# Eight of 22 row pairs by seven products in the first half of either down product, with activation sums on GpSimd

**Trace summary.** One profiled execution on the slowest core, in us unless ns is written; L12 is line 12 of the kernel. 1 busy time (PEld: TensorE's weight loads), 2 busy tenths in 40 slices (PEclk: granted clock), 3 DMA queues, 4 the chain that ended last, 5 costly groups with the idle time before them and its releaser, 6 DMA issues.

```text
span 2431.3 us, 32326 instructions
## 1 busy us (share of the span) xinstructions
PE 2410.6 (99%) x10933; PEld 1998.5 (82%) x10933; DVE 1840.5 (76%) x2219; ACT 1336.8 (55%) x1613; POOL 440.0 (18%) x867
## 2 busy tenths in 40 slices
PE   8999999999999999999999999999999999999998
PEld 7888888888888888888888888888888888888886
DVE  6999999987566456677676464465689999998885
ACT  6555555554555556657575444444655555555553
POOL 5211212201222003223242020010112121121000
PEclk9999999999999999999999999999999999999999
DMA  7777767767778765555665677676667777676665
GB/s 243 213 215 214 221 207 218 213 208 223 226 240 257 199 188 157 170 160 159 170 183 159 200 208 195 211 238 191 209 207 220 211 215 217 208 223 211 197 204 193
DMA packets 306063, 498.53 MB, mean 205 GB/s; under 512 B 28460, under 2 KB 102320, under 8 KB 305200
## 3 DMA queue, kind: packets, MB, share of 16 engines
q1 hardware_dynamic: 282336, 457.85, 62.7%
q0 software_dynamic: 23344, 38.95, 5.0%
q10 hardware_dynamic: 288, 0.52, 0.1%
HBM read 471.39 MB, written 8.52 MB: 197 GB/s over the span
## 4 chain that ended last, share of the span: by engine, by line
PE 92%; POOL 2%; DMA 2%; DVE 2%; SPq 1%; issue 1%; ACT 0%; DVEq 0%; POOLq 0%; ACTq 0%
PE acc L770 40%; PE acc L858 39%; PE mix L858 9%; POOL mkh L733 1%; DMA sq<-mk_scratch 1%; POOL mkh L730 1%; PE acc L795 1%; DMA post_a<-n_ffn_post 1%; SPq L438 0%; SPq L472 0%; PE mix L1082 0%; DVE wlo L1971 0%; PE acc L813 0%; PE mix L831 0%; PE mix L1128 0%
## 5 line engine op out<-in xcount | busy, mean ns | idle before, releaser
L1289 ACT ACTIVATE whi<-raw 128x1024 fp32r<-128x1024 f32 x860 | 902.3, 1056 | 972.4 <-PE acc L770 480.0
L1823 DVE TENSOR_TENSOR wlo<-raw,whi 128x1024 fp32r<-128x1024 f32 x568 | 687.3, 1228 | 322.8 <-ACT whi L1289 312.2
L1971 DVE TENSOR_TENSOR wlo<-raw,whi 128x2048 fp32r<-128x2048 f32 x146 | 333.6, 2285 | 54.1 <-ACT whi L1289 54.1
L770 PE MATMUL acc<-whi,u_hi 128*128 128x512 f32 x896 | 356.9, 398 | 0.0
L770 PE MATMUL acc<-whi,u_lo 128*128 128x512 f32 x896 | 349.4, 390 | 0.0
L770 PE MATMUL acc<-wlo,u_hi 128*128 128x512 f32 x896 | 349.1, 390 | 0.0
L387 POOL DMA_DIRECT2D nat<-nat x416 | 203.5, 498 | 791.9 <-DVE nat L2058 649.0
L858 PE MATMUL acc<-whi,x_hi 128*128 128x512 f32 x860 | 334.7, 389 | 0.3 <-DVE nat L1926 0.3
L858 PE MATMUL acc<-wlo,x_hi 128*128 128x512 f32 x860 | 334.6, 389 | 0.0
L858 PE MATMUL acc<-whi,x_lo 128*128 128x512 f32 x860 | 334.6, 389 | 0.0
L770 PEld LDWEIGHTS acc<-whi,u_lo 128*128 128x128 f32 x896 | 168.2, 188 | 35.8
(11 more groups left out here) (476 smaller groups left out, 3848.7 us busy)
## 6 DMA issues: line engine op xcount, KB each, us to landing
raw<-w_ffn_gu SPq DMA_DIRECT2D x352, 512.0 KB
raw<-w_ffn_down SPq DMA_DIRECT2D x176, 512.0 KB
raw<-w_in SPq DMA_DIRECT2D x224, 256.0 KB
raw<-w_in SPq DMA_DIRECT2D x96, 512.0 KB
raw<-w_mem_kv SPq DMA_DIRECT2D x32, 512.0 KB
raw<-w_out SPq DMA_DIRECT2D x32, 512.0 KB
nat<-nat POOLq DMA_DIRECT2D x416, 32.0 KB, 3.5
raw<-w_in SPq DMA_DIRECT2D x64, 128.0 KB
```

Of the source, the lines that this page charges most:

```text
L770: ins = nc.tensor.matmul(acc[:, par, t, :], x[:, k0 + k, cols], w[:, k, :], start=first and k == 0 and m == 0, stop=last and k == UK - 1 a ...
L1289: act(whi[:, l % RING], raw[:, l], ACT.Copy).then_inc(hi_ready, 1)
L1823: tt(wlo[:, l], raw[:, l], whi[:, l % RING].bitcast(fp32), ALU.subtract).then_inc(lo_ready, 1)
L1971: tt(wlo[:, g:g + 2], raw[:, g:g + 2], whi[:, g % RING:g % RING + 2].bitcast(fp32), ALU.subtract).then_inc(lo_ready, 2)
```

**Old kernel.**

| | us |
|---|---|
| three runs: median (lowest, highest) | 2431.99 (2430.88, 2434.75) |
| the profiled execution, its own time | 2433.06 |
| span of its trace | 2431.3 |
| TensorE matmul busy | 2410.6 (99%) |
| VectorE busy | 1840.5 (76%) |
| ScalarE busy | 1336.8 (55%) |
| GpSimd busy | 440.0 (18%) |

**Reference program.**

```python
def swiglu(x, w_gu, w_down):          # x: 256 x 2048, D_FF = 5632
    g, u = jnp.split(x @ w_gu, 2, axis=-1)
    return (jax.nn.silu(g) * u) @ w_down

h = h + 0.5 * rmsnorm(swiglu(rmsnorm(h, n_ffn1_pre), w_ffn1_gu, w_ffn1_down), n_ffn1_post)
...                                   # projections, mixer, output
h = h + 0.5 * rmsnorm(swiglu(rmsnorm(h, n_ffn2_pre), w_ffn2_gu, w_ffn2_down), n_ffn2_post)
```

**Modification.** Eight pairs instead of six go by seven products in the first half of either down product. The activation sums of the first of them stay on VectorE; those of the other seven are made by GpSimd, after it has issued the transfers of the last activation block. The two buffers of these sums move into `nat`, and the copy of the first block product waits until the last sums have been lowered. In the second half of the last product there are six such pairs as before, at the same places of the order, though some are other rows.

```diff
@@ -88,12 +88,13 @@
 TURN_AT, UPPER_AT, LOWER_AT = 4, 11, 12
 SEVEN_AT = (2, 4, 6)
 N7 = len(SEVEN_AT)
-DOWN_AT = (4, 7, 10, 13, 16, 19)
+DOWN_AT = (4, 6, 8, 10, 13, 15, 17, 19)
 D7 = len(DOWN_AT)
 SIDES_AHEAD = 3
-LAST_ORDER = (0, 1, 4, 2, 7, 3, 10, 5, 13, 6, 16, 8, 19, 9, 11, 12, 14, 15, 17, 18, 20, 21)
+LAST_ORDER = (0, 1, 4, 2, 6, 3, 8, 5, 10, 7, 13, 9, 15, 11, 12, 14, 16, 17, 18, 19, 20, 21)
 LAST_PAIRS = 14
-LAST_AT = tuple(LAST_ORDER.index(k) for k in DOWN_AT)
+LAST_AT = tuple(LAST_ORDER.index(k) for k in DOWN_AT[:6])
+L7 = len(LAST_AT)
 LAST_REST = U_F - LAST_PAIRS
 LAST_GATE = 2 * LAST_PAIRS + LAST_REST
 SPLIT_SMALL = 20
@@ -191,12 +192,11 @@
              ("mkh", [P, 2, SEQ], fp32), ("mvh", [P, 2, 256], fp32)],
             [("zbh", U4, f32r), ("zbl", U4, f32r), ("gap", [P, 8, P], fp32), ("sqh", [P, 8, P], f32r)],
             [("sql", [P, 8, P], f32r)],
-            [("down_hi", [P, D7, 4, P], f32r), ("down_lo", [P, D7, 4, P], f32r), ("down_a", [P, 2, UK, SEQ], fp32),
-             ("down_side", [P, 2, 4, P], fp32)],
+            [("down_hi", [P, D7, 4, P], f32r), ("down_lo", [P, D7, 4, P], f32r)],
             [("res_ffn2", [P, NT, D], fp32), ("post_ffn2", [P, D], fp32)])
         zbh, zbl, sqh, sql = (ov[k] for k in ("zbh", "zbl", "sqh", "sql"))
         x_hi, x_lo = ov["x_hi"], ov["x_lo"]
-        down_hi, down_lo, down_a, down_side = (ov[k] for k in ("down_hi", "down_lo", "down_a", "down_side"))
+        down_hi, down_lo = ov["down_hi"], ov["down_lo"]
         m_turned, m_swapped = ov["m_turned"][:, :], ov["m_swapped"][:, :]
 
         block_res, block_post = (None, res_mix, ov["res_ffn2"]), (None, post_mix, ov["post_ffn2"])
@@ -217,6 +217,9 @@
         nat, res, pr, yr, gates = (ov[k] for k in ("nat", "res", "pr", "yr", "gates"))
         wsum, wsum_hi, wsum_lo = ov["wsum"], ov["wsum_hi"], ov["wsum_lo"]
         gnorm, dnorm, side = ov["gnorm"], ov["dnorm"], ov["side"]
+
+        down_a = nat[:, 0, 0:2 * CW].rearrange("p (e k n) -> p e k n", e=2, k=UK)
+        down_side = nat[:, 1, 0:2 * CW].rearrange("p (e m n) -> p e m n", e=2, m=4)
 
         turned, swapped = nat[:, 0, D // 2:D], nat[:, 1, D // 2:D]
 
@@ -628,6 +631,26 @@
                 pl.wait_ge(sem("h_stored"), 4 * b * 16)
                 pl.dma_start(block_res[b][:, :, :], h_v).then_inc(sem("h_in"), 16)
 
+            def down_sides(f):
+
+                tt = nc.gpsimd.tensor_tensor
+                for e in range(1, D7):
+                    k, h = UK * DOWN_AT[e], e % 2
+                    a, side = down_a[:, h], down_side[:, h]
+                    step = lambda n: pl.wait_ge(sem("side"), 5 * (D7 + 1) * f + 5 * (e + 1) + n)
+                    if e == 1:
+                        step(0)
+                    else:
+                        pl.wait_ge(sem("down_lo"), f * D7 + e - 1)
+                    tt(a, act_hi[:, k:k + UK, :].bitcast(fp32), act_lo[:, k:k + UK, :].bitcast(fp32), ALU.add).then_inc(sem("side"), 1)
+                    step(1)
+                    tt(side[:, 3], a[:, 0, BOTTOM], a[:, 1, BOTTOM], ALU.subtract).then_inc(sem("side"), 1)
+                    tt(side[:, 1], a[:, 0, BOTTOM], a[:, 0, TOP], ALU.subtract).then_inc(sem("side"), 1)
+                    step(2)
+                    tt(side[:, 0], a[:, 0, TOP], side[:, 3], ALU.subtract).then_inc(sem("side"), 1)
+                    step(4)
+                    tt(side[:, 2], a[:, 1, TOP], side[:, 0], ALU.subtract).then_inc(sem("side"), 1)
+
             def swap_rows(r, dst, src, before):
 
                 pl.wait_ge(sem("rows_turned"), r + 1)
@@ -640,6 +663,7 @@
             pl.engine_nop().then_inc(sem("act_lo"), 1)
             for n in range(N_GU):
                 swap_act(n)
+            down_sides(0)
             pl.wait_ge(sem("act_lo"), N_GU + 1)
             pl.wait_ge(sem("sum_used"), sevens(0, N_GU, D7 - 1, 1, 1))
             for c in range(4):
@@ -747,7 +771,8 @@
 
             for n in range(N_GU, 2 * N_GU):
                 swap_act(n)
-            pl.wait_ge(sem("sum_used"), sevens(1, N_GU + 1, D7 - 1, 1, 1))
+            down_sides(1)
+            pl.wait_ge(sem("sum_used"), sevens(1, N_GU + 1, L7 - 1, 1, 1))
             fetch_block(2, a["n_ffn2_post"])
             rsqrt(R_D2, True, 0)
             rsqrt(R_D2, True, 1)
@@ -1423,6 +1448,8 @@
                 ac.wait_ge(unit_used, n + 1)
                 if h == 0:
                     ac.wait_ge(sem("product"), at(f * N_GU, i, 1, 0))
+                    if i is N_GU:
+                        ac.wait_ge(sem("down_lo"), (f + 1) * D7)
                 act(gate_t(0, h), mix[:, 0, :], ACT.Copy).then_inc(sem("first_copied"), 1)
 
             def quads(f, i):
@@ -2099,14 +2126,13 @@
                 ve.wait_ge(sem("squared"), 8 * (None, R_OUT, R_D2)[b] + 2 * c + 2)
                 nc.vector.engine_nop().then_inc(acc_out[par], 1)
 
-            def down_sides(f, e):
-
-                k, h = UK * DOWN_AT[e], e % 2
-                a, side = down_a[:, h], down_side[:, h]
-                step = lambda n: ve.wait_ge(sem("side"), 5 * (D7 + 1) * f + 5 * (e + 1) + n)
-
-                if e == 0:
-                    ve.wait_ge(unit_used, UB[f"down{f + 1}"])
+            def first_down_sides(f):
+
+                k = UK * DOWN_AT[0]
+                a, side = down_a[:, 0], down_side[:, 0]
+                step = lambda n: ve.wait_ge(sem("side"), 5 * (D7 + 1) * f + 5 + n)
+
+                ve.wait_ge(unit_used, UB[f"down{f + 1}"])
                 tt(a, act_hi[:, k:k + UK, :].bitcast(fp32), act_lo[:, k:k + UK, :].bitcast(fp32), ALU.add).then_inc(sem("side"), 1)
                 step(1)
                 tt(side[:, 3], a[:, 0, BOTTOM], a[:, 1, BOTTOM], ALU.subtract).then_inc(sem("side"), 1)
@@ -2134,7 +2160,7 @@
 
                 n0, q, i = UB["down2"] + 2 * U_F, QB["down2"] // 2, N_GU + 1
                 if j == 2 * LAST_AT[-1] + 2:
-                    first_sums(1, i, D7 - 1, 1)
+                    first_sums(1, i, L7 - 1, 1)
                 if j == 2 * LAST_AT[-1] + 3:
                     ve.wait_ge(sem("combined"), per_chunk(1, i, 4, 2))
                     tt(up_t(1, 1), mix[:, 1, :], gate_t(1, 1), ALU.add).then_inc(sem("combined"), 1)
@@ -2193,7 +2219,8 @@
                     tasks(j)
                     combine(f, N_GU, lambda j: n0 + j, U_F, DOWN_AT[-1], j)
                     if j % 2 == 0 and j // 2 + SIDES_AHEAD in DOWN_AT:
-                        down_sides(f, DOWN_AT.index(j // 2 + SIDES_AHEAD))
+                        if j // 2 + SIDES_AHEAD == DOWN_AT[0]:
+                            first_down_sides(f)
                     split_pairs(f, N_GU, DOWN_AT, n0 + j, j, (n0 + j + LOOK) // RAW + 1)
                     if j % 2 == 1 and j // 2 + SIDES_AHEAD in DOWN_AT:
                         down_sides_lower(f, DOWN_AT.index(j // 2 + SIDES_AHEAD))
```

**Effect.**

| | before | after |
|---|---|---|
| median of six runs (lowest, highest), us | 2432.38 (2430.88, 2434.75) | 2447.05 (2445.71, 2447.42) |
| span of the profiled execution, us | 2431.3 | 2445.2 |
| first half of the first down product, us | 116.0 (472.7 to 588.7) | 122.2 (472.7 to 594.9) |

What follows compares the result with a forecast made beforehand. The prediction took TensorE to bound the kernel where the change acts: 2431.99 us less 2.7 us for 12 saved matmuls plus 0.5 us for waits gave 2429.8 us, range 2427.8 to 2433.6.

Steps and rivals of the forecast that it cites:

- a seven saves three matmuls: First half of each down product: a pair by seven takes 21 matmuls instead of 24; four new sevens save 2.7 us.
- the close spacing: In each changed half, sevens stand every second pair six times, with one weight-sum buffer; called the tight place.
- 0.225 x 6 = 1.35 us: TensorE, first half of a down product: 0.225 us a matmul; 12 fewer over both halves, 2.7 us less.
- the 0.5 us that the forecast took off for waits at the close places: Both changed halves: 0.5 us of the gain lost to waits, including lowering the last activations beside the second seven.
- five sets of activation sums, 9.3 us a half: VectorE, each changed half: five sets of side sums leave it, 0.683 + 4 x 0.293 us each, 9.3 us.
- a set fitted into 10 us: GpSimd: a set of five operations takes at most 5.2 us, and one is wanted every 10 us.
- a net load on VectorE of about 1 us against 11 us of idle time: VectorE, per half: new sevens add 10.3 us, moved sums remove 9.3; some 11 us idle in 80 us.
- The forecast's strongest way to a slower kernel: Lengthened sum-buffer chain 0.6 us late at 12 close spacings: 7.2 us, ending at 2436.5; slower by over 0.2%: 0.08.

**Why the prediction was wrong.**

The forecast was 2429.8 us, with 2427.8 to 2433.6 as its range; the kernel takes 2447.05.

**The main cause.** GpSimd's activation sums, which read two tensors each, hold up VectorE's two-input operations that run beside them, and where the sevens now stand close together VectorE then feeds TensorE with nearly no time to spare. With the eight pairs kept and GpSimd's operations alone left out, the kernel took 2432.4 us; with the same operations put back on buffers whose contents nobody uses, 2446.6 us; with memsets in their place, which only write, 2431.2 us.

**What was right.** TensorE bounded these halves before the change, a seven saves three matmuls at 0.23 us, and the close spacing alone costs little. With GpSimd's sums left out the first half took 115.0 us against 116.0 before, where 0.225 x 6 = 1.35 us had been counted: about 1.0 us for each half came, so that some 0.7 us was lost in both halves together, near the 0.5 us that the forecast took off for waits at the close places. A gain of 2 us in 2432 is less than the runs settle; it was small from the start.

**The step that failed.** The forecast took five sets of activation sums, 9.3 us a half, off VectorE, set the work on GpSimd down as free so long as a set fitted into 10 us, and arrived at a net load on VectorE of about 1 us against 11 us of idle time. A set did fit (5.8 us, not the at most 5.2 us of the forecast). But it cost VectorE in waiting what it saved in work. Over the first half VectorE's operations became 13.2 us longer, by the rise of each mean times its count: 4.2 on the second weight sums, 3.9 on the other three, 2.7 on the remainders of single units, 1.7 on the remainders of the activation sums, 0.7 on the rest. That is 1.9 us for each of the seven sets, where a set done by VectorE itself had taken 1.83 us (0.68 for the addition, 1.15 for the four subtractions). So the net load was some 14 us and not 1. Summed over the half even that would have fitted: VectorE had been idle for 18.1 of the 116.0 us. But it fell together with the close sevens: between 494 and 534 us VectorE was busy for 39.78 of 40 us, and TensorE started 149 matmuls where it had started 178. So 6.2 us in the first half of the first down product and 6.1 in that of the second reached TensorE. Comparing sums of busy and idle time over 80 us could not have shown that.

**The other side was named, and mis-sized.** The forecast's strongest way to a slower kernel held GpSimd reading beside VectorE as a cause, at 0.6 us for each of 12 close spacings, 7.2 us in all, with small odds; no row was given for the 0.6. The two halves lost 12.3 us against before, and 14.3 us against the 2.0 us gain that was there. The trace before held a hint of the price. One GpSimd multiplication of 128x512, the one that the forecast used, took 1.03 us, and another of the same size 2.27 us. Two lines of it, and one of the fast kind:

```profile
915.97 1.48 DVE L1823 TENSOR_TENSOR wlo<-raw,whi 128x1024 fp32r<-128x1024 f32 x1 [0.77 <-ACT whi L1289]
...
916.32 2.27 POOL L711 TENSOR_TENSOR rg<-rg,gnorm 128x512 f32<-128x512 f32 x1
...
1007.93 1.03 POOL L700 TENSOR_TENSOR zbl<-tri,gs 128x512 fp32r<-128x512 f32 x1
```

The slow one ran beside a VectorE remainder, which took 1.48 us in place of 1.22. Beside the fast one VectorE did nothing until 1008.84 us. So 1.03 us was GpSimd's time next to an idle VectorE, and a busy neighbour had lengthened both (the two multiplications differ in layout too, so not all of 2.27 us need come from that).

**The rule behind it.** The Trainium skill, in SBUF — State Buffer, Who interferes with whom, states that a VectorE instruction with two SBUF inputs contends with a GpSimd instruction that reads SBUF, and not with one that only writes. The Trainium skill, in SBUF — State Buffer, SBUF: two separate sides, also states that whichever starts first has the shared pair of ports for its whole instruction while the other is blocked. The runs agree with the first: a weight sum on VectorE went from 0.69 to 1.66 us beside a GpSimd addition, and stayed at 0.69 us beside memsets. The records fit the second: that weight sum (502.77 to 504.43 us) ended 0.55 us after GpSimd's addition beside it (502.21 to 503.88 us), close to the 0.69 us that it takes alone.

**Was the spacing innocent?** Alone, yes: 115.0 us a half. But it took the reserve. With the six pairs at their old places, and five sets on GpSimd, the first half lost 2.3 us and the kernel took 2438.6 us; at the close places seven sets cost 6.2 us. And with all eight sets on VectorE at the close places the kernel took 2462.8 us, since ScalarE waited for up to 4.07 us for the activation sums before it split the next weights. So neither engine made these sums there for nothing.

**What stays open.** 1.6 of the 13.9 us between the two traces lie outside the two halves. From the end of the first half to the end of the second gate and up product it takes 1600.5 us before and 1602.1 after; single traces of the other kernels, with nothing changed there, gave 1599.8 to 1602.5, so it may be scatter. What exactly the engines share was not measured, only that GpSimd's additions and subtractions collide with VectorE's operations and that its memsets do not; an operation of GpSimd with a single input was not tried. Why 1.0 us a half came of the 1.35 us counted was not taken apart either.

**What to carry to other kernels.**

Moving work from VectorE to GpSimd relieves VectorE only if the two don't read at the same time: here, with two-input operations on both engines, each set moved cost VectorE 1.9 us in longer operations for 1.83 us saved, while GpSimd worked 5.8 us on it. Before such a move, look at where VectorE stands near 100% of a stretch, and place GpSimd's reading work elsewhere, or give it work that only writes. And a busy time counts waiting of this kind as work (13.2 us of VectorE's over the first half): compare the mean of an unchanged operation before and after.

**What the runs showed of the hardware.**

- A GpSimd addition and a two-input VectorE operation beside it lengthen each other: 0.69 to 1.66 us on VectorE, and on GpSimd 1.58 us on average for a 128x512 addition, where a 128x512 multiplication took 1.03 us in the mixer stage while VectorE was idle.
- Twelve memsets a set, 26.3 us in the half, left VectorE's operations at their lengths (second weight sum 692 ns).
- With eight sets on VectorE, TensorE stood idle for up to 3.33 us at a time, and the granted clock fell: 0.91 on average from 512 to 532 us, between its two levels of 1.2 and 2.4 GHz, after such waits; from 532 to 552 us, where TensorE was busy throughout, it was 1.00. In the changed kernel, whose matmuls waited for at most 0.9 us at a time, it stayed at 1.00 in the stretches shown.
